# Gate and up products of a feed-forward stage: from one matmul per product to three matmuls of split operands

## The chip, the cores and the metric

The kernel runs on eight cores of one Trainium2 chip, the same program on each. Each core handles its own 128 tokens of a prompt of 1024 and one sample token, 129 columns in all. The time is that of the slowest core, in device microseconds (us). An execution is profiled in addition; its trace names the engines PE (TensorE, matmuls), PEld (the weight loads of TensorE), DVE (VectorE), ACT (ScalarE), POOL (GpSimd) and SP (the queue that starts most DMAs).

## The reference

One layer of a hybrid decoder: a mixer with two recurrences (RWKV-7 and gated linear attention), then a feed-forward network, then a last norm. The change lies in the feed-forward network alone:

```python
xn = rmsnorm(h, params['norm_ffn'][l])
gate, up = split_cols(xn @ params['ffn_w_gu'][l], (FFN_HIDDEN, FFN_HIDDEN))
h = h + ((jax.nn.silu(gate) * up) @ params['ffn_w_down'][l]).astype(h.dtype)
...
y = rmsnorm(h, params['norm_final'])
```

The model width is 1024, the hidden width 2816, and everything is in 32-bit floats.

## The kernel before

Activations lie transposed: a tile has 128 channels on the partitions and tokens along the free dimension. The width of 1024 is KT = 8 such tiles, the hidden width FT = 22, and a core's own tokens are NO = 129 columns. The program is written engine by engine, with semaphores between the engines; each engine works its instructions off in the written order.

The stages, in order of time: entry (norm of the input, low-rank inputs), four heads of gated linear attention, eight pairs of RWKV heads, and from about 950 us the part that the change touches. There the last parts of the output projection are added (`out_parts`), DVE makes the residual `H`, ACT its squares `SQ`, PE sums them over the channels (`mean_square`), ACT makes the inverse root `RS` in two instructions (`inverse_rms`), and DVE multiplies `H` by it to the normed input `X2`, eight tiles of 128 x 129.

The gate and up projections are 44 units (`UNITS`), gate and up in turn, each of 128 hidden channels. A unit's weights are a slot of 128 x 1024 floats in `UR`, 16 slots in rotation; SP loads slot u again once unit u - 16 is through. PE multiplies the unit's eight weight tiles of 128 x 128 with the eight tiles of `X2` into one of four banks. For a gate unit ACT takes the bank through Silu into `HID`; for an up unit DVE multiplies its bank into the same tile of `HID`. The down projection follows, 8 x 22 products, then a second norm and the stores.

Two types of product are used. Most, the gate and up products among them, are of type float32: one call of `nc.tensor.matmul` stands in the trace as two matmul records with a weight load each. The key and value projections (`wide`, `values`) are split: an operand a is rounded to type float32r by ACT (the high part), DVE or POOL takes a minus the rounded a (the low part, again float32r), and `split_mm` adds high x high, high x low and low x high into the same bank. Each of these three calls stands in the trace as one matmul record with one weight load. Their moving operand is 342 or 256 columns wide.

All matmuls are recorded under the line of the helper `mm`, L613.

Of the kernel before, what the change touches and what calls it, by code (L numbers as in the profile page):

```python
# [12 lines left out]
F32 = mybir.dt.float32  # L13
# [3 lines left out]
ALU = mybir.AluOpType  # L17
# [5 lines left out]
P = 128  # L23
D = 1024
# [95 lines left out]

NU, ND, NB = 16, 4, 4
UNITS = 2 * FT
OUT_GROUPS = ((0, (0, 1, 2)), (1, (3, 4, 5)), (4, (6, 7)))
# [48 lines left out]
def hybrid_step(nc, xT, xo, gains, consts, w_lo, w_glo, mu_lo, w_gla, w_gla2, glapar, w_pair, par,  # L172
                gla_s, wkv_s, w_o, w_gu, w_d, yT, shT, wkvp, glap, wkvs, glas):
    with ExitStack() as ctx:
# [16 lines left out]
        def take(n):  # L191
            nonlocal o
            s = o
            o += n + (-n % 8)
            assert o <= END, o
            return s
# [13 lines left out]
        WVH, WVL = rounded("wv_high", ws_at + 2048, 2 * D), rounded("wv_low", ws_at + 4096, 2 * D)  # L210
        WGH, WGL = rounded("wglo_high", END - 2 * D, D), rounded("wglo_low", END - D, D)
        kept = ctx.enter_context(nc.sbuf_tensor("kept", [P, PHASE], F32))
        phase = ctx.enter_context(nc.sbuf_tensor("phase", [P, END - PHASE], F32))
# [113 lines left out]
        HX = at(xo_at, KT, NO)  # L327
        H, X2, SQ = [at(take(KT * NO), KT, NO) for _ in range(3)]
        HID = at(take(FT * NO), FT, NO)
        RS = at(take(NO), NO)  # L330

        slot_loaded = [sem(f"slot{j}_loaded") for j in range(NU)]
# [64 lines left out]
        ms_rs = sem("inverse_rms_ready")  # L397
        xn2_ready = sem("ffn_input_ready")
        silu_ready, hid_ready = sem("silu_ready"), sem("hidden_ready")
# [13 lines left out]
        def _(sp):  # L413
# [104 lines left out]

            for u in range(UNITS):
                if u == NU - 2:  # L520
                    sp.wait_ge(out_done, len(OUT_GROUPS))
                if u >= NU:
                    sp.wait_ge(unit_done, u - NU + 1)
                sp.dma_start(UR[u % NU], w_gu[u // 2, :, u % 2 * D:(u % 2 + 1) * D]).then_inc(u_loaded[u % NU], 16)
                if u == NU:
                    for m in range(ND):
                        sp.dma_start(DR[m], w_d[m, :, :]).then_inc(d_loaded[m], 16)
# [3 lines left out]
            for kt in range(KT):  # L531
                sp.wait_ge(yn_ready, kt + 1)
                sp.dma_start(yT[kt, :, :], X2[:, kt, :]).then_inc(stored, 16)
            sp.wait_ge(g_stored, 32 * GH)
# [76 lines left out]
        def _(pe):  # L611
# [476 lines left out]

            def unit(u, x):
                pe.wait_ge(u_loaded[u % NU], 16 * (u // NU + 1) + LOADED_AHEAD[u % NU])  # L1090
                if u >= NB:
                    taken(u - NB)
                for kt in range(KT):
                    last = mm(bank[u % NB][:, 0:NO], UR[u % NU][:, kt * P:kt * P + P], x[:, kt, :], kt == 0, kt == KT - 1)
                last.then_inc(unit_done, 1)

# [9 lines left out]
            mean_square(0)  # L1106
            pe.wait_ge(xn2_ready, KT)
            for u in range(UNITS):
                unit(u, X2)
            for m in range(KT):  # L1110
# [11 lines left out]
        def _(act):  # L1122
# [285 lines left out]
            def inverse_rms(n):  # L1408
# [3 lines left out]
                f(RS, RS, ACT.Exp, scale=-0.5).then_inc(ms_rs, 1)  # L1412

            for m in range(KT):
                act.wait_ge(h_ready, m + 1)
                f(SQ[:, m, :], H[:, m, :], ACT.Square).then_inc(sq2, 1)
            inverse_rms(0)
            tables(SILU)
            for ft in range(FT):
                act.wait_ge(unit_done, 2 * ft + 1)  # L1420
                f(HID[:, ft, :], bank[2 * ft % NB][:, 0:NO], ACT.Silu).then_inc(silu_ready, 1)
            tables(LN_EXP)
            for m in range(KT):
# [5 lines left out]
        def _(dve):  # L1429
# [374 lines left out]
            for m in range(KT):  # L1804
                dve.wait_ge(out_done, m // 3 + 1)
                V_.scalar_tensor_tensor(H[:, m, :], bank[OUT_GROUPS[m // 3][0]][:, m % 3 * NO:(m % 3 + 1) * NO], 0.5, HX[:, m, :], ALU.mult, ALU.add
                                        ).then_inc(h_ready, 1)
            dve.wait_ge(ms_rs, 1)
            for kt in range(KT):
                V_.scalar_tensor_tensor(X2[:, kt, :], H[:, kt, :], GAINS[:, 1, kt:kt + 1], RS, ALU.mult, ALU.mult  # L1810
                                        ).then_inc(xn2_ready, 1)
            for ft in range(FT):
                dve.wait_ge(unit_done, 2 * ft + 2)
                dve.wait_ge(silu_ready, ft + 1)
                V_.tensor_tensor(HID[:, ft, :], bank[(2 * ft + 1) % NB][:, 0:NO], HID[:, ft, :], ALU.mult
                                 ).then_inc(hid_ready, 1)
            for m in range(KT):
                dve.wait_ge(down_done, m + 1)
                V_.tensor_tensor(H[:, m, :], bank[5 + m % 2][:, 0:NO], H[:, m, :], ALU.add).then_inc(y_ready, 1)  # L1819
            dve.wait_ge(ms_rs, 2)  # L1820
            for kt in range(KT):
                V_.scalar_tensor_tensor(X2[:, kt, :], H[:, kt, :], GAINS[:, 2, kt:kt + 1], RS, ALU.mult, ALU.mult
                                        ).then_inc(yn_ready, 1)
# [103 lines left out]
```

## Time and profile before

| | |
|---|---|
| median of 3 runs | 1096.06 us (1093.13 to 1099.92) |
| profiled execution | 1095.32 us |
| its span on the slowest core (core 0) | 1093.5 us, mean granted clock 0.927 |
| spans of the other cores | 1075.3 to 1087.5 us |
| busy on core 0: PE, PEld, DVE, ACT, POOL | 1006.0, 887.3, 466.1, 321.1, 146.0 us |

The span goes from the first to the last instruction of a core; a little under 2 us of the execution's time lies outside it. A matmul's duration in the trace is longer than its distance from the next one, since matmuls are pipelined; so it is the distance between the starts that tells what one costs. The granted clock is a share of 2.4 GHz; it is at one of two levels at a time, 1.00 or 0.50, and a figure in between is the mean of a stretch.

### The profile page before, as it was taken

To read this page: it belongs to the slowest core of one execution; us is meant where nothing else is said; L and a number is where in the kernel's file an instruction comes from. 1 tells how busy PE (TensorE), PEld (TensorE's weight loads), DVE (VectorE), ACT (ScalarE), POOL (GpSimd) and SP (SyncE) were. 2 spreads that over 40 slices of the span, in tenths; PEclk is the share of its full clock that TensorE was granted. 3 is DMA by queue.
4 is the path that set the end of the run, shared out by engine and by line. 5 is a ranking of instruction groups with operands and counts; after the bars stand their busy time and mean duration, and the time that the engine had idled before them with its cause. 6 is when DMAs were issued, how large, how long until landed. Compare 5 with 4: busy or idle time off the path is not lost.

```text
span 1093.5 us, 27232 instructions; the slowest of 8 cores (1075.3 to 1093.5 us)
## 1 busy us (share of the span) xinstructions
PE 1006.0 (92%) x12400; PEld 887.3 (81%) x12400; DVE 466.1 (43%) x1043; ACT 321.1 (29%) x552; POOL 146.0 (13%) x85
## 2 busy tenths in 40 slices
PE   6799999998898998999999999999989977889996
PEld 3789989898797688698688688688787777689996
DVE  0933343433354464464564554555555543310001
ACT  4452423332450430431431441431332320110010
POOL 0300000001031211211311311311320310000000
PEclk9899999999899899899899899899899899599998
DMA  8320313122121111111221130130232066069751
GB/s 254 124 59 25 107 31 100 55 58 56 48 38 40 62 27 41 62 27 41 62 37 32 61 64 4 61 66 3 65 81 80 12 175 209 11 229 298 264 188 44
DMA packets 74516, 90.23 MB, mean 83 GB/s; under 512 B 54160, under 2 KB 57440, under 8 KB 72224
## 3 DMA queue, kind: packets, MB, share of 16 engines
q1 hardware_dynamic: 73456, 86.37, 27.5%
q0 software_dynamic: 944, 2.11, 0.7%
q8 instruction: 98, 1.61, 0.6%
q14 instruction: 18, 0.15, 0.0%
HBM read 80.06 MB, written 8.40 MB: 81 GB/s over the span
## 4 chain that ended last, share of the span: by engine, by line
PE 76%; DVE 8%; DMA 6%; issue 4%; ACT 3%; SPq 1%; DVEq 0%; ACTq 0%
PE bank L613 75%; DMA kept<-in_w_gu 2%; DMA gram_relay<-phase 1%; ACT phase L1129 1%; DMA phase<-in_w_glo 1%; DMA phase<-gram_relay 1%; DVE phase L1613 1%; PE bank L923 1%; DVE phase L1608 1%; DVE phase L1483 1%; ACT L1125 1%; SPq L422 1%; PE bank L899 0%; DVE phase L1775 0%; DVE phase L1624 0%
## 5 line engine op out<-in xcount | busy, mean ns | idle before, releaser
L613 PEld LDWEIGHTS bank<-phase 64*64 64x64 f32 (+2 forms) x4504 | 175.8, 141 | 80.8 <-issue 44.8
L613 PE MATMUL bank<-phase 64*64 64x64 f32 (+3 forms) x4504 | 218.6, 234 | 14.7 <-issue 4.5
L613 PE MATMUL bank<-phase,kept 64*64 64x64 f32 (+2 forms) x2368 | 214.5, 266 | 11.2 <-DMA kept<-in_consts 6.8
L613 PEld LDWEIGHTS bank<-phase,kept 64*64 64x64 f32 (+1 forms) x2368 | 182.9, 169 | 27.4 <-issue 8.0
L613 PE MATMUL bank<-x_parts,wk_high 128*128 128x342 f32 x624 | 155.8, 333 | 14.1 <-DVE x_parts L1467 9.6
L613 PE MATMUL bank<-kept 128*128 128x129 f32 (+3 forms) x752 | 147.7, 334 | 12.4 <-DVE phase L1483 3.2
L613 PEld LDWEIGHTS bank<-kept 128*128 128x128 f32 (+1 forms) x752 | 106.3, 205 | 29.3 <-issue 6.7
L613 PEld LDWEIGHTS bank<-x_parts,wk_high 128*128 128x128 f32 x624 | 107.3, 192 | 19.1 <-issue 10.2
L1129 ACT ACTIVATE phase<-bank,kept 128x342 f32<-128x342 f32 (+2 forms) x120 | 62.2, 535 | 181.4 <-PE bank L613 177.6
L613 PE MATMUL bank<-kept,phase 64*64 64x64 f32 (+2 forms) x2072 | 93.3, 232 | 23.8 <-issue 23.4
L613 PEld LDWEIGHTS bank<-kept,phase 64*64 64x64 f32 (+2 forms) x2072 | 86.3, 147 | 27.9 <-issue 26.3
L613 PE MATMUL bank<-x_parts,wv_high 128*128 128x342 f32 x384 | 102.0, 349 | 0.0
L613 PE MATMUL bank<-wv_high,x_parts 128*128 128x256 f32 (+1 forms) x544 | 100.3, 284 | 1.7 <-ACT phase L1209 1.7
L613 PE MATMUL bank<-x_parts,wk_low 128*128 128x342 f32 x312 | 101.2, 324 | 0.0
L1129 ACT ACTIVATE phase<-phase 128x1025 f32<-128x1025 f32 (+4 forms) x93 | 76.3, 835 | 64.8 <-DVE phase L1819 37.7
L1129 ACT ACTIVATE phase<-bank 128x512 f32<-128x512 f32 (+1 forms) x102 | 45.3, 478 | 145.9 <-PE bank L613 94.6
L613 PEld LDWEIGHTS bank<-wv_high,x_parts 128*128 128x128 f32 (+1 forms) x544 | 80.9, 182 | 3.6 <-ACT phase L1209 2.1
L613 PE MATMUL bank<-wv_low,x_parts 128*128 128x256 f32 (+1 forms) x288 | 79.2, 280 | 0.0
L1624 DVE SCALAR_TENSOR_TENSOR phase<-bank,phase 128x64 f32<-128x64 f32 x128 | 35.9, 281 | 80.1 <-PE bank L613 79.0
L613 PEld LDWEIGHTS bank<-x_parts,wv_high 128*128 128x128 f32 x384 | 64.6, 194 | 5.4 <-issue 0.5
L613 PE MATMUL bank<-x_parts,wv_low 128*128 128x342 f32 x192 | 62.2, 324 | 0.0
L613 PEld LDWEIGHTS bank<-x_parts,wk_low 128*128 128x128 f32 x312 | 60.0, 192 | 0.0
(149 smaller groups left out, 947.7 us busy)
## 6 DMA issues: line engine op xcount, KB each, us to landing
kept<-in_w_gu SPq DMA_DIRECT2D x44, 512.0 KB, 18.8
kept<-in_w_pair SPq DMA_DIRECT2D x32, 512.0 KB, 5.3
kept<-in_w_d SPq DMA_DIRECT2D x8, 1408.0 KB, 9.8
kept<-in_w_gla SPq DMA_DIRECT2D x8, 1024.0 KB, 6.6
phase<-in_xT SPq DMA_DIRECT2D x8, 513.0 KB, 10.0
kept<-in_w_gla SPq DMA_DIRECT2D x8, 512.0 KB, 6.6
gram_relay<-phase SPq DMA_DIRECT2D x16, 256.0 KB, 3.9
kept<-in_w_o SPq DMA_DIRECT2D x8, 512.0 KB, 5.6
```

The costliest lines, as they stand in the source:

```text
L422: sp.dma_start(GPAR, glapar[:, :]).then_inc(par_loaded, 16)
L613: return nc.tensor.matmul(out, lhsT, rhs, start=start, stop=stop)
L923: last = nc.tensor.transpose(bank[TOKENS_BANK[m]][:, c * P:(c + 1) * P], src[:, (4 * (m % 2) + c) * P:(4 * (m % 2) + c + 1) * P], IDF)
L1125: nc.scalar.add_instruction(mybir.InstLoadActFuncSet(name=nc.get_next_instruction_name(), act_func_set_id=which, ins=[], outs=[]))
L1129: return nc.scalar.activation(out, in_, func, bias=bias, scale=scale)
L1483: ins = V_.scalar_tensor_tensor(dst[:, c0:c0 + m], bank[b][:, 0:m], rest, t0[:, c0:c0 + m], ALU.mult, ALU.add)
L1608: V_.scalar_tensor_tensor(K, K, par1(P_KK), EM, ALU.mult, ALU.mult).then_inc(kk_ready, 1)
L1613: V_.tensor_tensor(AR0, K[:, 0:T].rearrange("p (c t) -> p c t", t=CR), EP[:, :, 0:CR], ALU.mult).then_inc(ar_ready, 1)
L1624: V_.scalar_tensor_tensor(SS[(c + 1) % 2], bank[3][:, 0:HD], DC[:, c:c + 1], NS[:, c, :], ALU.mult, ALU.add).then_inc(s_ready, 1)
```

## The change

The gate and up products become split products, as in the key and value projections. ACT rounds each unit's weights to their high part (`part_high`), DVE takes the low part (`part_low`); both lie in four slots (`NSPLIT`), so that unit u + 4 can be split once unit u is through. The normed input is split likewise, tile by tile (`x2_hi`, `x2_low`), with a column of zeros behind its 129, which makes 130. A loaded slot of `UR` is free once its low part is made. The first four units are now worked off together, tile by tile of the input; the others one after the other, as before.

```diff
+        ff_at = PHASE + 6136
+        F_X = rounded("ffn_x_parts", ff_at, 2 * KT, NO + 1)
+        F_XH, F_XL = F_X[:, 0:KT, :], F_X[:, KT:2 * KT, :]
+        F_W = rounded("ffn_weight_parts", ff_at + 2080, 2 * NSPLIT, D)
+        F_WH, F_WL = F_W[:, 0:NSPLIT, :], F_W[:, NSPLIT:2 * NSPLIT, :]
...
                 if u >= NU:
-                    sp.wait_ge(unit_done, u - NU + 1)
+                    sp.wait_ge(f_lo, u - NU + 1)
...
-            def unit(u, x):
-                pe.wait_ge(u_loaded[u % NU], 16 * (u // NU + 1) + LOADED_AHEAD[u % NU])
-                if u >= NB:
-                    taken(u - NB)
-                for kt in range(KT):
-                    last = mm(bank[u % NB][:, 0:NO], UR[u % NU][:, kt * P:kt * P + P], x[:, kt, :], kt == 0, kt == KT - 1)
-                last.then_inc(unit_done, 1)
+            def unit(u, kts=range(KT)):
+                if kts[0] == 0:
+                    pe.wait_ge(f_lo, u + 1)
+                    if u >= NB:
+                        taken(u - NB)
+                for kt in kts:
+                    k = slice(kt * P, kt * P + P)
+                    last = split_mm(bank[u % NB][:, 0:NO + 1], F_WH[:, u % NSPLIT, k], F_WL[:, u % NSPLIT, k], F_XH[:, kt, :],
+                                    F_XL[:, kt, :], kt == 0, kt == KT - 1)
+                if kts[-1] == KT - 1:
+                    last.then_inc(unit_done, 1)
...
-            pe.wait_ge(xn2_ready, KT)
-            for u in range(UNITS):
-                unit(u, X2)
+            for kt in range(KT):
+                pe.wait_ge(x2_lo, kt + 1)
+                for u in range(NB):
+                    unit(u, (kt,))
+            for u in range(NB, UNITS):
+                unit(u)
...
+            def part_high(u):
+                if u < UNITS:
+                    act.wait_ge(u_loaded[u % NU], 16 * (u // NU + 1) + LOADED_AHEAD[u % NU])
+                    if u >= NSPLIT:
+                        act.wait_ge(unit_done, u - NSPLIT + 1)
+                    nc.scalar.copy(F_WH[:, u % NSPLIT, :], UR[u % NU]).then_inc(f_hi, 1)
+
+            act.wait_ge(merged, NP)
+            act.wait_ge(s_stored, 16 * NP)
+            part_high(0)
             for m in range(KT):
                 act.wait_ge(h_ready, m + 1)
                 f(SQ[:, m, :], H[:, m, :], ACT.Square).then_inc(sq2, 1)
+            for u in range(1, NSPLIT):
+                part_high(u)
             inverse_rms(0)
             tables(SILU)
+            for kt in range(KT):
+                act.wait_ge(xn2_ready, kt + 1)
+                nc.scalar.copy(F_XH[:, kt, :], X2[:, kt, :]).then_inc(x2_hi, 1)
+
             for ft in range(FT):
                 act.wait_ge(unit_done, 2 * ft + 1)
                 f(HID[:, ft, :], bank[2 * ft % NB][:, 0:NO], ACT.Silu).then_inc(silu_ready, 1)
+                part_high(2 * ft + NSPLIT)
+                part_high(2 * ft + NSPLIT + 1)
...
+            def part_low(u):
+                if u < UNITS:
+                    dve.wait_ge(f_hi, u + 1)
+                    V_.tensor_tensor(F_WL[:, u % NSPLIT, :], UR[u % NU], F_WH[:, u % NSPLIT, :].bitcast(F32), ALU.subtract
+                                     ).then_inc(f_lo, 1)
...
+            for u in range(NSPLIT):
+                part_low(u)
+            step(V_.memset(X2[:, :, NO:NO + 1], 0.0))
             dve.wait_ge(ms_rs, 1)
             for kt in range(KT):
-                V_.scalar_tensor_tensor(X2[:, kt, :], H[:, kt, :], GAINS[:, 1, kt:kt + 1], RS, ALU.mult, ALU.mult
+                V_.scalar_tensor_tensor(X2[:, kt, 0:NO], H[:, kt, :], GAINS[:, 1, kt:kt + 1], RS, ALU.mult, ALU.mult
                                         ).then_inc(xn2_ready, 1)
+                if kt:
+                    x2_low(kt - 1)
+            x2_low(KT - 1)
             for ft in range(FT):
                 dve.wait_ge(unit_done, 2 * ft + 2)
                 dve.wait_ge(silu_ready, ft + 1)
                 V_.tensor_tensor(HID[:, ft, :], bank[(2 * ft + 1) % NB][:, 0:NO], HID[:, ft, :], ALU.mult
                                  ).then_inc(hid_ready, 1)
+                part_low(2 * ft + NSPLIT)
+                part_low(2 * ft + NSPLIT + 1)
```

How the instructions stand on PE from the last part of the output projection on, before the change. A row is line, operation, output and inputs by the program's names, and the shape that is moved; x8 is eight alike in a row, each of them one call (two records in the trace for float32, one for a split product). The weights are in `kept`, the input in `phase`.

```order
L613 MATMUL bank4<-kept 128x129 x2
L613 MATMUL bank7<-phase,kept 128x129 x8
L613 MATMUL bank0<-phase,kept 128x129 x8
L613 MATMUL bank1<-phase,kept 128x129 x8
L613 MATMUL bank2<-phase,kept 128x129 x8
L613 MATMUL bank3<-phase,kept 128x129 x8
```

And with the change, from the same place on (the helper's line is L623 now); the four rows of three stand there eight times, and then the rows of 24 begin:

```order
L623 MATMUL bank4<-kept 128x129 x2
L623 MATMUL bank7<-phase,kept 128x129 x8
L623 MATMUL bank0<-ffn_x_parts,ffn_weight_parts 128x130 x3
L623 MATMUL bank1<-ffn_x_parts,ffn_weight_parts 128x130 x3
L623 MATMUL bank2<-ffn_x_parts,ffn_weight_parts 128x130 x3
L623 MATMUL bank3<-ffn_x_parts,ffn_weight_parts 128x130 x3
...
L623 MATMUL bank0<-ffn_x_parts,ffn_weight_parts 128x130 x24
```

A unit has 24 calls where it had eight, and the first four units end together.

On ACT, from the squares of the residual to the second Silu, before:

```order
L1129 ACTIVATE kept<-kept 128x129
L1129 ACTIVATE phase<-phase 128x129 x8
L1129 ACTIVATE phase<-bank,kept 128x129
L1129 ACTIVATE phase<-phase 128x129
L1125 ACT_TABLE_LOAD
L1129 ACTIVATE phase<-bank 128x129 x22
```

And with the change (CAST rows are the roundings):

```order
L1146 ACTIVATE kept<-kept 128x129
L1436 CAST ffn_weight_parts<-kept 128x1024
L1146 ACTIVATE phase<-phase 128x129 x8
L1436 CAST ffn_weight_parts<-kept 128x1024 x3
L1146 ACTIVATE phase<-bank,kept 128x129
L1146 ACTIVATE phase<-phase 128x129
L1142 ACT_TABLE_LOAD
L1450 CAST ffn_x_parts<-phase 128x130 x8
L1146 ACTIVATE phase<-bank 128x129
L1436 CAST ffn_weight_parts<-kept 128x1024 x2
```

Three of the four first roundings now stand between the squares and the inverse root, and two behind each Silu.

On DVE, from the end of the mixer's merge on, before:

```order
L1658 TENSOR_TENSOR kept<-kept 128x129
L1806 SCALAR_TENSOR_TENSOR phase<-bank,kept 128x129 x8
L1810 SCALAR_TENSOR_TENSOR phase<-phase,kept 128x129 x8
L1815 TENSOR_TENSOR phase<-bank,phase 128x129 x22
L1819 TENSOR_TENSOR phase<-bank,phase 128x129 x8
```

And with the change:

```order
L1693 TENSOR_TENSOR kept<-kept 128x129
L1841 SCALAR_TENSOR_TENSOR phase<-bank,kept 128x129 x8
L1846 TENSOR_TENSOR ffn_weight_parts<-kept,ffn_weight_parts 128x1024 x4
L1855 MEMSET phase 128x8
L1858 SCALAR_TENSOR_TENSOR phase<-phase,kept 128x129 x2
L1851 TENSOR_TENSOR ffn_x_parts<-phase,ffn_x_parts 128x130
...
L1866 TENSOR_TENSOR phase<-bank,phase 128x129
L1846 TENSOR_TENSOR ffn_weight_parts<-kept,ffn_weight_parts 128x1024 x2
```

Four subtractions of 1024 columns stand between the residual and the normed input, and two behind each product of gate and up.

## Rows read from the trace of the kernel before

**Rows 1.** The page's chain that ended last, share of the span by line.

```profile
PE bank L613 75%; DMA kept<-in_w_gu 2%; DMA gram_relay<-phase 1%; ACT phase L1129 1%; DMA phase<-in_w_glo 1%; DMA phase<-gram_relay 1%; DVE phase L1613 1%; PE bank L923 1%; DVE phase L1608 1%; DVE phase L1483 1%; ACT L1125 1%; SPq L422 1%; PE bank L899 0%; DVE phase L1775 0%; DVE phase L1624 0%
```

**Rows 2.** Busy time by stretch (us), slowest core; (x) counts instructions.

```profile
core 0: us, PE busy (x) PEld busy (x) DVE busy (x) ACT busy (x) POOL busy (x), PEclk, DMA share, GB/s
42.00:56.00 14.00, 14.00 (x91) 14.00 (x90) 12.13 (x9) 7.19 (x7) 2.07 (x2) 1.00 0.04 1
118.00:119.00 1.00, 1.00 (x11) 1.00 (x10) 0.97 (x2) 0.32 (x1) 0.00 (x0) 1.00 0.94 262
120.00:140.00 20.00, 20.00 (x171) 20.00 (x170) 3.33 (x9) 5.61 (x14) 0.00 (x0) 1.00 0.12 38
604.00:605.00 1.00, 1.00 (x10) 0.81 (x9) 0.57 (x3) 0.68 (x1) 0.00 (x0) 1.00 0.06 16
930.00:950.00 20.00, 18.02 (x117) 12.96 (x116) 5.39 (x20) 1.99 (x5) 1.11 (x2) 0.52 0.04 16
962.00:965.00 3.00, 2.83 (x13) 2.83 (x14) 0.12 (x1) 0.00 (x0) 0.00 (x0) 0.50 0.00 0
970.00:1030.00 60.00, 59.85 (x536) 59.66 (x535) 4.97 (x17) 4.46 (x16) 0.00 (x0) 1.00 1.00 325
```

**Rows 3.** Order of time, 954 to 970 us: start, length, engine, instruction, [idle before].

```profile
954.76 0.71 ACT L1129 ACTIVATE phase<-phase 128x129 f32<-128x129 f32 x3 [3.84 <-DVE phase L1806]
...
955.98 1.37 ACT L1129 ACTIVATE phase<-phase 128x129 f32<-128x129 f32 x5 [0.51 <-DVE phase L1806]
...
956.27 2.87 PE L613 MATMUL bank<-phase,kept 128*128 128x129 f32 x16
...
956.51 0.49 DVE L1806 SCALAR_TENSOR_TENSOR phase<-bank,kept 128x129 f32<-128x129 f32 x2 [0.17 <-PE bank L613]
959.18 0.37 ACT L1129 ACTIVATE phase<-bank,kept 128x129 f32<-128x129 f32 x1 [1.83 <-PE bank L613]
...
959.92 2.20 DVE L1810 SCALAR_TENSOR_TENSOR phase<-phase,kept 128x129 f32<-128x129 f32 x8 [2.92 <-ACT phase L1129]
...
962.17 23.05 PE L613 MATMUL bank<-phase,kept 128*128 128x129 f32 x192 [3.04 <-DVE phase L1810]
965.61 0.28 ACT L1129 ACTIVATE phase<-bank 128x129 f32<-128x129 f32 x1 [4.42 <-PE bank L613]
...
969.18 0.28 ACT L1129 ACTIVATE phase<-bank 128x129 f32<-128x129 f32 x1 [3.29 <-PE bank L613]
```

**Rows 4.** Order of time: float32 records of one and of 64 columns, their loads.

```profile
118.37 0.53 PEld L613 LDWEIGHTS bank<-phase 128*128 128x128 f32 x4
118.48 0.50 PE L613 MATMUL bank<-phase 128*128 128x1 f32 x4
118.82 0.30 PEld L613 LDWEIGHTS bank<-wv_high,x_parts 128*128 128x128 f32 x2
...
604.32 0.30 PEld L613 LDWEIGHTS bank<-kept,phase 128*128 128x128 f32 x2
604.53 0.30 PEld L613 LDWEIGHTS bank<-phase,kept 128*128 128x128 f32 x2
```

**Rows 5.** Order of time: split records, and two of their loads after a pause.

```profile
57.77 0.28 PE L613 MATMUL bank<-wv_high,x_parts 128*2 128x256 f32 x1
...
59.61 0.40 PE L613 MATMUL bank<-wv_high,x_parts 128*128 128x256 f32 x2
...
462.75 0.30 PEld L613 LDWEIGHTS bank<-x_parts,wv_high 128*128 128x128 f32 x2
463.01 0.19 PEld L613 LDWEIGHTS bank<-x_parts,wv_low 128*128 128x128 f32 x1
```

**Rows 6.** Instructions on a split weight, count: least, median, greatest length in ns.

```profile
L1136 ACT CAST wk_high<-kept x12: 1035/1057/1057, 59.3 to 796.3; 128x1024 fp32r<-128x1024 f32 x12
L1447 DVE TENSOR_TENSOR wk_low<-kept,wk_high x4: 1215/1218/1225, 60.3 to 220.9; 128x1024 fp32r<-128x1024 f32 x4
```

More of the change, by code:

```diff
@@ L121 @@
 NU, ND, NB = 16, 4, 4
+NSPLIT = 4
 UNITS = 2 * FT
@@ L327, in hybrid_step @@
         HX = at(xo_at, KT, NO)
-        H, X2, SQ = [at(take(KT * NO), KT, NO) for _ in range(3)]
+        H, SQ = [at(take(KT * NO), KT, NO) for _ in range(2)]
+        X2 = at(take(KT * (NO + 1)), KT, NO + 1)
         HID = at(take(FT * NO), FT, NO)
         RS = at(take(NO), NO)
+        assert o <= ff_at
         slot_loaded = [sem(f"slot{j}_loaded") for j in range(NU)]
@@ L397, in hybrid_step @@
         ms_rs = sem("inverse_rms_ready")
-        xn2_ready = sem("ffn_input_ready")
+        xn2_ready, x2_hi, x2_lo = sem("ffn_input_ready"), sem("ffn_input_high_ready"), sem("ffn_input_low_ready")
+        f_hi, f_lo = sem("ffn_weights_high_ready"), sem("ffn_weights_low_ready")
         silu_ready, hid_ready = sem("silu_ready"), sem("hidden_ready")
@@ L532, in _ @@
                 sp.wait_ge(yn_ready, kt + 1)
-                sp.dma_start(yT[kt, :, :], X2[:, kt, :]).then_inc(stored, 16)
+                sp.dma_start(yT[kt, :, :], X2[:, kt, 0:NO]).then_inc(stored, 16)
             sp.wait_ge(g_stored, 32 * GH)
@@ L1807, in _, with x2_low @@
                                         ).then_inc(h_ready, 1)
+            def part_low(u):
[3 more added lines that the diff above has]
+                                     ).then_inc(f_lo, 1)
+            def x2_low(kt):
+                dve.wait_ge(x2_hi, kt + 1)
+                V_.tensor_tensor(F_XL[:, kt, :], X2[:, kt, :], F_XH[:, kt, :].bitcast(F32), ALU.subtract).then_inc(x2_lo, 1)
+            for u in range(NSPLIT):
+                part_low(u)
+            step(V_.memset(X2[:, :, NO:NO + 1], 0.0))
             dve.wait_ge(ms_rs, 1)
             for kt in range(KT):
-                V_.scalar_tensor_tensor(X2[:, kt, :], H[:, kt, :], GAINS[:, 1, kt:kt + 1], RS, ALU.mult, ALU.mult
+                V_.scalar_tensor_tensor(X2[:, kt, 0:NO], H[:, kt, :], GAINS[:, 1, kt:kt + 1], RS, ALU.mult, ALU.mult
                                         ).then_inc(xn2_ready, 1)
+                if kt:
+                    x2_low(kt - 1)
+            x2_low(KT - 1)
             for ft in range(FT):
@@ L1821, in _ @@
             for kt in range(KT):
-                V_.scalar_tensor_tensor(X2[:, kt, :], H[:, kt, :], GAINS[:, 2, kt:kt + 1], RS, ALU.mult, ALU.mult
+                V_.scalar_tensor_tensor(X2[:, kt, 0:NO], H[:, kt, :], GAINS[:, 2, kt:kt + 1], RS, ALU.mult, ALU.mult
                                         ).then_inc(yn_ready, 1)
```

1 line of the change is left out of this document (added).

## The prediction

> **What bounds the kernel now.** I read the page first, then the busy shares by stage, then the order of time around the edit. On the page TensorE (PE) carries three quarters of the chain that ended last, all through the helper that records every matmul [rows 1]; that is an average over stages, so the stage of the edit has to be read by itself. In the table by stage, from 970 to 1030 us PE and its weight loads are both busy without a gap at a granted clock of 1.00, VectorE (DVE) and ScalarE (ACT) under a tenth of the time, and the DMA engines all of it [rows 2]. In the order of time PE waits once around the edit: 3.04 us for the normed input, before the first gate product at 962.17 us [rows 3]. So the feed-forward stage is a PE stream: what a product costs on PE is what the stage costs, and the work on ACT and DVE is covered as long as PE needs more than they do.
>
> What one record costs now: the Silu instructions on ACT follow PE, one for two units, at 965.61 and again at 969.18 us [rows 3]. Two units are 16 products of two records each, so a record takes 3.57 / 32 = 0.1116 us; 536 records in 59.85 us [rows 2] give the same. Gate and up are 44 x 8 = 352 products, 704 records, 78.6 us.
>
> **The change, part by part.** The whole sum is made against the profiled execution's 1095.3 us; the median of the three runs is 0.7 above it.
>
> *Records.* Each product becomes three records of 130 columns: 1056 in place of 704. What such a record costs no row shows, since the narrowest split record in the trace moves 256 columns. Two kinds of cost can set it: the columns that are moved, and the load of its 128 x 128 weights, which is done anew for each record (the page has as many loads as matmuls). The load can be seen alone where hardly anything is moved: four records of one column at 118.48 us, with weights of 128 x 128, have their loads at 118.37 and the next ones at 118.82, 0.112 us apiece; records of 64 columns at 604 us have theirs 0.105 us apart [rows 4]. All this at full clock [rows 4]. That is the pace of today's 129-column records too. And a split weight loads no faster: two of them in a row after a pause, at 462.75 us, last 0.30 us where one lasts 0.19, so the second comes 0.11 behind [rows 5]. Hence I take 0.1116 us for the new record as well: 1056 x 0.1116 = 117.8 us, **39.3 us more**. Lower end 0.108 (between the 0.105 and the 0.112): 114.0, or 35.4 more. Upper end the 256-column split record, 20.0 us / 171 = 0.117 [rows 5]: 123.6, or 45.0 more; it bounds a record of half as many columns from above, unless it is worked off in several passes (a rival). The 0.112 is nearest because it has the same weights and fewer columns. That the columns alone would be cheap is seen in the same group: 256 columns over two-column weights take (59.61 - 57.77) / 16 = 0.115 us, hardly less than over 128, so there it was the columns; at 130 the load takes over.
>
> *The way to the first record.* ACT casts one weight before the squares of the residual (free: it waits 3.84 us ahead of them, though the cast must wait for the merge) and three behind them, ahead of the two instructions of the inverse root. The squares end at 957.35; three casts of 1.05 [rows 6] end at 960.5, where today the root starts at 959.18 [rows 3]. DVE ends the residual at 957.0 and then takes four subtractions of 1.22 [rows 6], each behind its cast: the last ends at about 962.1. Only then come the input's multiplications (2.20 / 8 = 0.275 each), today from 959.92. Two of them, a cast and a subtraction of 130 columns, about 0.3 each, and PE starts at 963.3 instead of 962.17: **1.1 us more** (0.5 to 1.6). The rest of the input follows at 0.6 us per tile, under the 12 records (1.34 us) that PE has for each in the new order.
>
> *Clock at the start.* PE pauses today from 959.14 to 962.17 [rows 3], and the first 13 records run at a clock of 0.50, 2.83 / 13 = 0.218 us each [rows 2]. The longer pause will leave it at half too, and the stretch at half should be about twice as long: **1.4 us more** (0 to 2.8; the rival below is its far end).
>
> *A hole behind the first four units.* Their last records now end almost together. Unit 4 needs slot 0 of the parts: Silu (0.28), cast (1.05), subtraction (1.22) and three handovers of about 0.1 after unit 0, 2.85 us; PE has only the 9 records of units 1 to 3 in between, 1.0 us. **1.9 us more** (0.5 to 2.9). From then on ACT needs 0.28 + 2 x 1.05 = 2.4 us for two units, DVE 0.29 + 2 x 1.22 = 2.7, PE 48 x 0.1116 = 5.4, so both are covered; the cover would be gone below 0.057 us a record.
>
> *At nothing.* SP's queue keeps its order; a slot is now waited for by its subtraction instead of its unit's end, so loads can start earlier, at about 958 us instead of behind the first unit. Today the loads take the DMA engines whole from 970 to 1030 [rows 2], and PE, busy for 59.85 of those 60 us, hardly waits; a stage that is 40 us longer needs them later. The larger input tile, the other buffer addresses, the memset of one column (0.1) and the down projection change nothing on the path: the last unit's product is needed only by the 22nd record pair of the down projection, as today.
>
> Sum: 39.3 + 1.1 + 1.4 + 1.9 = 43.7 on 1095.3 is 1139.0, and 1139.7 by the median. Ends: 36.4 and 52.3.
>
> One rule weighed against the rows: the clock stands at 1.00 from 970 to 1030, with PE busy throughout [rows 2]. The Trainium skill's page "TensorE: Matmul & The Clock Gate", section "Seeing it yourself", says that from three cores of a die in dense matmuls on, the die is held at 13/16 of the clock. By that rule the records would take an estimated 117.8 x 16 / 13 = 145 us and the sum 1166; the trace does not show it in this stage, and it gets a chance under 0.01.
>
> **The rivals.**
>
> *The weights come in behind the moving columns* (the side that is not slower). Then a record costs its columns. From 14.0 us / 91 = 0.154 at 342 columns and 0.117 at 256 [rows 5] a line leads to 0.063 at 130: 66.5 us, 12.1 less, and with some 4 us for start and hole the time is about 1088, within 1% of before. It decides from the point at which a load takes less than 0.074 us (78.6 / 1056). For it: the split records so far do show their columns, and a load of few columns was never tried with this type. Against it: the pair of loads 0.11 apart [rows 5] is this very type. The Trainium skill's page "TensorE: Matmul & The Clock Gate", section "Back-to-back issue gap", gives about 81 ns for a sustained stream of load and matmul at 128 columns; by that estimate 85.5 us and about 1106. The single-column rows speak against that figure for these weights. Chance 0.08.
>
> *The clock stays at half.* The stream starts at half, after a pause, and moves fewer columns in the same time than today's. At 0.218 a record [rows 2] all 1056 take 230 us, and the time is about 1250. For it: from 930 to 950 us the clock stood at 0.52 though PE counts as busy for 18.0 of 20 us [rows 2]. Against it: there the weight loads were busy 13 of 20 us and each step waited for DVE, while the new stream never waits; today it rose to full within 2.8 us. Chance 0.08.
>
> *A narrow split record is worked off in several passes*, like a whole product without a split. At 2 x 0.1116 each, 1056 take 236 us, 157 more: about 1255. No row has one so narrow; 256 and 342 columns show a single pass. Chance 0.04.
>
> That the change is not what it says can be excluded: the built program has 1056 matmuls of 130 columns where 352 of 129 stood.
>
> **How the numbers follow.** The forecast has 0.80, and its own range is 1132 to 1149. That alone holds about 0.77, so the range goes a little further on both sides, to loads partly hidden (0.102 us a record, 1129) and to one more stretch of some 20 us at half clock (1160). One per cent, 11 us, is about what a measurement of this kernel can tell from no change: slower has the forecast and the two dear rivals, and a little of the first; same has most of the first rival; faster only what of it lies under 1085.
>
> **What would show it.** 24 records of a unit in 2.68 us, so Silu instructions 5.36 us apart; loads busy all the time, at a distance of 0.11; a first record at about 963; a pause of some 2 us on PE after the 96th record; clock 1.00 after at most 7 us. Wrong would be: a distance of 0.06 to 0.08 (first rival), 0.22 with clock 0.50 (second) or 0.22 with clock 1.00 (third); or PE waiting for DVE in every unit, which would mean that the subtractions are far slower than today's.

## The result and the profile after

The change makes the kernel slower by 13.6%: 1242.41 us (median of four executions, 1241.98 to 1244.45) against 1097.26 us (four, 1093.13 to 1099.92), a ratio of 1.136 with a 95% interval of 1.131 to 1.141. The forecast was 1139, in a range that ended at 1160. The time is that of the second rival, the clock that stays at half (about 1250, chance 0.08). Executions in which one die ran at a lower clock than the other are left out of every comparison here.

From the profile page of the kernel after the change: the row of the granted clock in 40 slices (in tenths), the chain by line that answers to [rows 1], and the groups of the new records and their loads (busy us, mean ns of one, then idle us and what ended most of it):

```profile
PEclk9899999998989998989899899997995555555589
...
PE bank L623 81%; ACT phase L1146 1%; DMA phase<-in_xT 1%; PE bank L933 1%; DMA gram_relay<-phase 1%; DVE phase L1643 1%; DVE phase L1648 1%; DVE phase L1518 1%; DMA phase<-gram_relay 1%; ACT L1142 1%; PE bank L909 0%; PE bank L897 0%; DVE phase L1810 0%; DVE phase L1659 0%; DVE ffn_weight_parts L1846 0%
...
L623 PE MATMUL bank<-ffn_x_parts,ffn_weight_parts 128*128 128x130 f32 x1056 | 225.8, 415 | 4.5 <-DVE ffn_x_parts L1851 3.8
L623 PEld LDWEIGHTS bank<-ffn_x_parts,ffn_weight_parts 128*128 128x128 f32 x1056 | 225.4, 333 | 4.9 <-DVE ffn_x_parts L1851 4.0
```

The fives at the end of the clock's row are the feed-forward stage, and the records cost 225.8 / 1056 = 0.2138 us each where 0.1116 was forecast. Busy shares by stretch on the slowest core, the view of [rows 2]:

```profile
core 3: us, PE busy (x) PEld busy (x) DVE busy (x) ACT busy (x) POOL busy (x), PEclk, DMA share, GB/s
950.00:960.00 10.00, 6.16 (x33) 5.96 (x32) 7.52 (x17) 7.90 (x17) 0.00 (x0) 0.67 0.48 126
960.00:970.00 10.00, 10.00 (x47) 10.00 (x48) 3.01 (x13) 1.80 (x6) 0.00 (x0) 0.50 1.00 312
...
1000.00:1050.00 50.00, 50.00 (x236) 50.00 (x236) 12.79 (x15) 11.29 (x15) 0.00 (x0) 0.50 0.32 105
1150.00:1190.00 40.00, 40.00 (x189) 40.00 (x189) 5.70 (x8) 6.36 (x9) 0.00 (x0) 0.50 0.00 1
...
1186.20:1190.40 4.20, 4.20 (x21) 4.20 (x22) 0.29 (x1) 0.00 (x0) 0.00 (x0) 0.50 0.00 0
1191.00:1235.00 44.00, 38.67 (x347) 38.48 (x345) 4.53 (x16) 3.17 (x10) 0.00 (x0) 1.00 0.43 140
```

PE and its loads are busy 50.00 of 50 us, and the granted clock is 0.50 (1.2 GHz) all the same, from the first record to the last. It rises at about 1190.6 us, 4.4 us into the down projection, whose records are float32 with 129 columns. All eight cores show this: half clock for 229 to 232 us. Before the change the same view had a mean of 1.00 from 970 to 1030 us [rows 2]. It is not the loads from memory: in the last row of the stage the DMA engines stand still.

Order of time around the first records (start, length, [idle before]), which answers to [rows 3]:

```profile
957.11 0.36 ACT L1146 ACTIVATE phase<-bank,kept 128x129 f32<-128x129 f32 x1
...
959.96 20.74 PE L623 MATMUL bank<-ffn_x_parts,ffn_weight_parts 128*128 128x130 f32 x96 [3.84 <-DVE ffn_x_parts L1851]
...
978.82 0.28 ACT L1146 ACTIVATE phase<-bank 128x129 f32<-128x129 f32 x1 [15.98 <-PE bank L623]
...
981.35 3.89 PE L623 MATMUL bank<-ffn_x_parts,ffn_weight_parts 128*128 128x130 f32 x17 [0.64 <-DVE ffn_weight_parts L1846]
```

The pause ahead of the stream is 3.84 us where it was 3.04, and behind the first four units PE waits 0.64 us for the next split weight. From this the difference adds up. Stream: 225.8 against 80.0 (704 x 0.1116 and 1.4 for its first 13 records at half), 145.8. Pause 0.8, hole 0.6, and 4.4 us of the down projection at half, 2.2. Together 149.4. The slowest core is another one now and got to the stage 3.0 us earlier (first record at 959.96 where core 0 with the longer pause would have had 962.97), so 146.4; the spans differ by 1240.4 - 1093.5 = 146.9.

So nearly all of the loss is a clock that stays low under a stream with hardly a gap. Two questions follow: is the forecast's price of a record right at full clock, and what keeps the clock down?

### The profile page after: what moved, and what is told of

The parts are those of the page before. It is cut to its first block, busy times and chain, and to the rows that moved or that the text cites. A ratio compares the mean times of both kernels' runs of the same rounds, so it can differ in the third digit from the quotient of the medians.

```text
span 1240.4 us, 28083 instructions; the slowest of 8 cores (1222.8 to 1240.4 us)
## 1 busy us (share of the span) xinstructions
PE 1144.8 (92%) x12752; PEld 1030.7 (83%) x12752; DVE 525.0 (42%) x1096; ACT 366.8 (30%) x604; POOL 145.7 (12%) x85
## 4 chain that ended last, share of the span: by engine, by line
PE 83%; DVE 7%; issue 4%; ACT 3%; DMA 2%; POOL 0%; SPq 0%; DVEq 0%; ACTq 0%
PE bank L623 81%; ACT phase L1146 1%; DMA phase<-in_xT 1%; PE bank L933 1%; DMA gram_relay<-phase 1%; DVE phase L1643 1%; DVE phase L1648 1%; DVE phase L1518 1%; DMA phase<-gram_relay 1%; ACT L1142 1%; PE bank L909 0%; PE bank L897 0%; DVE phase L1810 0%; DVE phase L1659 0%; DVE ffn_weight_parts L1846 0%
## 5 line engine op out<-in xcount | busy, mean ns | idle before, releaser
L623 PEld LDWEIGHTS bank<-phase 64*64 64x64 f32 (+2 forms) x4504 | 174.2, 139 | 86.6 <-issue 44.0
L623 PE MATMUL bank<-phase 64*64 64x64 f32 (+3 forms) x4504 | 216.9, 233 | 24.2 <-DVE phase L1659 12.6
L623 PE MATMUL bank<-ffn_x_parts,ffn_weight_parts 128*128 128x130 f32 x1056 | 225.8, 415 | 4.5 <-DVE ffn_x_parts L1851 3.8
L623 PEld LDWEIGHTS bank<-ffn_x_parts,ffn_weight_parts 128*128 128x128 f32 x1056 | 225.4, 333 | 4.9 <-DVE ffn_x_parts L1851 4.0
L623 PE MATMUL bank<-x_parts,wk_high 128*128 128x342 f32 x624 | 154.5, 331 | 14.3 <-issue 9.8
L623 PE MATMUL bank<-kept 128*128 128x129 f32 (+3 forms) x752 | 142.6, 327 | 10.6 <-DVE phase L1518 3.2
L623 PE MATMUL bank<-phase,kept 64*64 64x64 f32 (+3 forms) x1664 | 135.4, 262 | 8.5 <-DMA kept<-in_consts 6.9
L623 PEld LDWEIGHTS bank<-kept 128*128 128x128 f32 (+1 forms) x752 | 104.7, 202 | 26.8 <-issue 6.3
L623 PEld LDWEIGHTS bank<-phase,kept 64*64 64x64 f32 (+1 forms) x1664 | 105.0, 160 | 24.4 <-issue 7.8
L623 PEld LDWEIGHTS bank<-x_parts,wk_high 128*128 128x128 f32 x624 | 106.5, 191 | 19.0 <-issue 10.3
L623 PE MATMUL bank<-kept,phase 64*64 64x64 f32 (+2 forms) x2072 | 90.4, 227 | 21.1 <-issue 20.7
L623 PEld LDWEIGHTS bank<-kept,phase 64*64 64x64 f32 (+2 forms) x2072 | 83.4, 142 | 25.2 <-issue 23.5
L623 PE MATMUL bank<-x_parts,wv_high 128*128 128x342 f32 x384 | 104.2, 355 | 0.0
L623 PE MATMUL bank<-wv_high,x_parts 128*128 128x256 f32 (+1 forms) x544 | 100.3, 284 | 1.6 <-ACT phase L1226 1.6
L623 PE MATMUL bank<-x_parts,wk_low 128*128 128x342 f32 x312 | 100.4, 322 | 0.0
L623 PEld LDWEIGHTS bank<-wv_high,x_parts 128*128 128x128 f32 (+1 forms) x544 | 80.9, 182 | 3.5 <-ACT phase L1226 2.0
L623 PE MATMUL bank<-wv_low,x_parts 128*128 128x256 f32 (+1 forms) x288 | 79.2, 280 | 0.0
L1866 DVE TENSOR_TENSOR phase<-bank,phase 128x129 f32<-128x129 f32 x22 | 6.4, 293 | 171.5 <-PE bank L623 171.5
L623 PEld LDWEIGHTS bank<-x_parts,wv_high 128*128 128x128 f32 x384 | 66.3, 198 | 5.5 <-issue 0.5
```

The costliest lines, as they stand in the source:

```text
L623: return nc.tensor.matmul(out, lhsT, rhs, start=start, stop=stop)
```

## The experiments

**1. A start at full clock.** Twenty float32 products that nobody reads fill the pause in front of the stream.

```diff
             mean_square(0)
+            for n in range(20):
+                mm(bank[6][:, 0:NO], ONES, SQ[:, 0, :], True, True)
             for kt in range(KT):
```

> Twenty float32 products nobody reads stand in the pause ahead of the first unit, so that the stream of split products begins at full clock. Theory A (the stream cannot raise the clock, but would hold it; the pause alone decided): clock 1.00 from the first record on, records 0.107 to 0.112 us apart, 1133 to 1142 us. Theory B (this stream cannot hold the clock either, whatever it begins at): the clock falls to 0.50 inside the stage and stays there, records 0.213 apart, 1240 to 1246 us.

Measured: 1230.7 us (1226.8 to 1230.9), ratio 1.120 (1.112 to 1.129). The time is nearer to theory B, but neither theory came as stated. Busy shares on the slowest core, and PE in the order of time:

```profile
957.00:967.00 10.00, 10.00 (x93) 10.00 (x91) 2.21 (x10) 1.55 (x6) 0.00 (x0) 1.00 1.00 349
967.00:970.00 3.00, 1.45 (x11) 1.30 (x10) 2.22 (x3) 3.00 (x6) 0.00 (x0) 0.85 1.07 383
970.00:1000.00 30.00, 30.00 (x143) 30.00 (x142) 8.02 (x10) 6.78 (x10) 0.00 (x0) 0.50 0.71 233
1100.00:1150.00 50.00, 50.00 (x236) 50.00 (x235) 12.80 (x15) 11.34 (x15) 0.00 (x0) 0.50 0.00 1
```

```profile
956.88 10.92 PE L623 MATMUL bank<-ffn_x_parts,ffn_weight_parts 128*128 128x130 f32 x96
969.36 6.03 PE L623 MATMUL bank<-ffn_x_parts,ffn_weight_parts 128*128 128x130 f32 x27 [1.55 <-DVE ffn_weight_parts L1848]
```

The first 96 records ran at full clock (1.00), 10.92 / 96 = 0.114 us each. Then came the hole behind the first four units, at full clock now 1.55 us of idle, 1.83 from record to record. On every core the clock fell within 4 us of the start of this hole and stayed at half for 205 to 208 us. So the hole is a suspect, and a stream that has fallen does not rise again.

**2. Twice the columns.** The moving operand is widened to 256 columns. The sums of the columns behind the first 130 are read by nobody, the input's buffer is one tile longer for them, and PE waits for all eight input tiles before it begins.

```diff
...
-                    last = split_mm(bank[u % NB][:, 0:NO + 1], F_WH[:, u % NSPLIT, k], F_WL[:, u % NSPLIT, k], F_XH[:, kt, :],
-                                    F_XL[:, kt, :], kt == 0, kt == KT - 1)
+                    xh, xl = [F_FLAT[:, j * (NO + 1):j * (NO + 1) + 256] for j in (kt, KT + kt)]
+                    last = split_mm(bank[u % NB][:, 0:256], F_WH[:, u % NSPLIT, k], F_WL[:, u % NSPLIT, k], xh,
+                                    xl, kt == 0, kt == KT - 1)
...
-                pe.wait_ge(x2_lo, kt + 1)
+                pe.wait_ge(x2_lo, KT)
...
```

> Each split record moves 256 columns in place of 130; the columns past 130 are the neighbouring tiles' and their sums are not read. All tiles of the input are awaited before the first record, which adds about 4 us. Theory 1 (the moved columns decide the clock; type and loads do not): clock 0.50 for a few us, then 1.00, records 0.117 apart, 1145 to 1153 us. Theory 2 (loads one behind the other, or the split type, keep the clock at half): 256 columns at half clock take 0.213 too, so nothing changes but the start: 1242 to 1250 us.

Measured: 1150.0 us (1148.2 to 1152.3), ratio 1.047 (1.042 to 1.052). Theory 1 holds.

```profile
970.00:980.00 10.00, 9.59 (x60) 9.59 (x61) 0.29 (x1) 0.03 (x1) 0.00 (x0) 0.71 1.00 382
980.00:1100.00 120.00, 118.51 (x996) 118.30 (x995) 51.50 (x61) 46.96 (x63) 0.00 (x0) 1.00 0.39 129
```

The same 1056 loads, twice the columns, and the kernel is over 90 us faster than the change: on every core the clock rises from half to full 3.6 to 6.0 us after the first record (0.71 is the mean of both), and a hole of 1.77 us from record to record, in the second row, does not bring it down. So it is not the number of loads nor the traffic nor the work on ACT and DVE that keeps the clock low.

**3. Fewer columns in float32.** The kernel before, with 65 of the 129 columns moved for seven of the eight tiles of each unit (the other columns of gate and up get a wrong sum, so part of the computation is left out). No splitting, no split type, 704 records.

```diff
+                    n = 65 if kt else NO
-                    last = mm(bank[u % NB][:, 0:NO], UR[u % NU][:, kt * P:kt * P + P], x[:, kt, :], kt == 0, kt == KT - 1)
+                    last = mm(bank[u % NB][:, 0:n], UR[u % NU][:, kt * P:kt * P + P], x[:, kt, 0:n], kt == 0, kt == KT - 1)
```

> The kernel before, its float32 gate and up products moving 65 of 129 columns in seven of eight input tiles (the other columns are left out there). A float32 record passes its columns twice, so it moves as much as a split record of 130, over the same kind of weights. Theory 1 (the moved columns decide): cores that begin the stage at half clock stay there, records 0.213 apart, up to 704 x 0.213 = 150 us for 78.6, 1160 to 1172 us. Theory 2 (the split type decides): the load sets the pace at full clock, records 0.112 apart, 1094 to 1099 us.

Measured: 1164.6 us (1164.5 and 1164.7), ratio 1.060 (1.052 to 1.068). Theory 1 holds. Busy shares:

```profile
960.00:970.00 10.00, 7.98 (x38) 7.98 (x38) 2.26 (x9) 1.32 (x2) 0.00 (x0) 0.57 0.49 123
970.00:1100.00 130.00, 130.00 (x610) 130.00 (x610) 5.57 (x19) 5.29 (x19) 0.00 (x0) 0.50 0.44 155
```

Half the columns, and the kernel is 67 us slower: half clock on all cores for 150 to 154 us, neighbouring records of 65 columns 0.213 us apart. So the type is not the cause either. Busy without a gap, 130.00 of 130 us, is not what raises the clock.

**4. The splitting without its products.** Weights and input are split as in the change, but PE multiplies the unsplit float32 tiles, in the change's order of units. This prices all the small terms together.

```diff
+                    sp.wait_ge(unit_done, u - NU + 1)
...
-                    last = split_mm(bank[u % NB][:, 0:NO + 1], F_WH[:, u % NSPLIT, k], F_WL[:, u % NSPLIT, k], F_XH[:, kt, :],
-                                    F_XL[:, kt, :], kt == 0, kt == KT - 1)
+                    last = mm(bank[u % NB][:, 0:NO], UR[u % NU][:, k], X2[:, kt, 0:NO], kt == 0, kt == KT - 1)
```

> All of the splitting as in the change, with its waits and the new order of the first four units, but PE multiplies the unsplit float32 operands as before. The prediction's terms for the way to the first record (0.5 to 1.6), the clock at the start (0 to 2.8) and the hole behind the first four units (0.5 to 2.9) give 1.0 to 7.3 us over the kernel before, middle 4.4: 1098 to 1105 us. The rival that the split work itself holds PE up in every unit would give 44 x 0.5 us or more: over 1115.

Measured: 1104.6 us (eight executions, 1099.1 to 1114.1), ratio 1.0066 (1.0008 to 1.0124), 7 us with an uncertainty of 6. Busy shares on the slowest core, and PE in the order of time:

```profile
960.00:970.00 10.00, 8.81 (x54) 8.81 (x55) 4.09 (x18) 2.70 (x9) 0.00 (x0) 0.66 0.00 0
970.00:980.00 10.00, 8.11 (x58) 7.92 (x57) 6.33 (x8) 6.47 (x9) 0.00 (x0) 0.83 0.79 224
980.00:1040.00 60.00, 59.45 (x529) 59.10 (x529) 42.88 (x50) 37.33 (x50) 0.00 (x0) 1.00 0.89 305
```

```profile
961.19 10.19 PE L624 MATMUL bank<-phase,kept 128*128 128x129 f32 x64 [3.64 <-DVE ffn_x_parts L1851]
973.28 11.96 PE L624 MATMUL bank<-phase,kept 128*128 128x129 f32 x90 [1.89 <-DVE ffn_weight_parts L1846]
```

The pause is 3.64 us, the hole 1.89 (2.17 from record to record). Both bring the clock down here too, on most cores for 6.8 and for 3.4 us, and both times these records bring it back. On two of the eight cores the hole did not lower the clock at all. The small terms are small, and the time lies within what was expected; what differs from the change is the stream that runs into the same pauses.

**5. Full clock without an interruption.** The pause filled with 36 products, and the units one after another from the start, so that there is no hole.

```diff
-            for kt in range(KT):
-                pe.wait_ge(x2_lo, kt + 1)
-                for u in range(NB):
-                    unit(u, (kt,))
-            for u in range(NB, UNITS):
+            for n in range(36):
+                mm(bank[6][:, 0:NO], ONES, SQ[:, 0, :], True, True)
+            pe.wait_ge(x2_lo, KT)
+            for u in range(UNITS):
                 unit(u)
```

> Full clock at the start (36 float32 products nobody reads fill the pause) and no hole: the units go one after the other from the first, behind all tiles of the input, which adds about 4 us. Theory A (the stream cannot raise the clock, but holds it as long as nothing interrupts it; in the run before, the hole of 1.83 us behind the first four units let it fall): clock 1.00 through the stage, records 0.107 to 0.112 apart, 1135 to 1146 us. Theory B (the stream cannot hold the clock for long in any case): it falls to 0.50 within some 10 to 20 us without any hole, 1225 to 1245 us.

Measured: 1135.8 us (1131.3 to 1147.3), ratio 1.041 (1.030 to 1.051). Theory A holds. Busy shares on the slowest core, and the group of the new records (busy us, mean ns, idle us):

```profile
978.00:988.00 10.00, 10.00 (x93) 10.00 (x91) 2.56 (x3) 3.47 (x5) 0.00 (x0) 1.00 0.99 333
1000.00:1050.00 50.00, 50.00 (x450) 50.00 (x449) 24.80 (x29) 21.04 (x28) 0.00 (x0) 1.00 0.67 232
1050.00:1095.00 45.00, 45.00 (x406) 45.00 (x404) 18.59 (x23) 17.79 (x24) 0.00 (x0) 1.00 0.00 1
```

```profile
L623 PE MATMUL bank<-ffn_x_parts,ffn_weight_parts 128*128 128x130 f32 x1056 | 118.1, 275 | 0.0
```

The very records of the change, at clock 1.00 on all cores to the last one: 118.1 us, 0.1118 each, where the prediction had 117.8. Against its own order without the fill (next) that is 107 us. A fast clock is held, where a slow one is not left.

**6. The plain order alone**, as above without the 36 products.

> The change with its units in plain order, behind all tiles of the input, and nothing in the pause: no hole, but a start at half clock. Both theories expect half clock through the stage, records 0.213 apart, and a start some 4 us later with 0.6 us of the hole saved: 1243 to 1248 us. A time of 1140 to 1150 would mean that the order of the first units, not the start, kept the clock at half.

Measured: 1242.4 us (1242.3 and 1242.4), ratio 1.137 (1.124 to 1.149), just below what both theories had. Busy shares:

```profile
970.00:1100.00 130.00, 130.00 (x611) 130.00 (x611) 33.26 (x39) 28.13 (x37) 0.00 (x0) 0.50 0.41 131
1100.00:1180.00 80.00, 80.00 (x377) 80.00 (x377) 18.20 (x22) 16.19 (x22) 0.00 (x0) 0.50 0.00 1
```

No hole at all, a pause of 6.8 to 8.1 us ahead, and 232 us at half on all cores. The order of units does not matter by itself; the pause ahead of the stream is enough. The late start of experiment 2, a pause of 7.3 us, is not what raised the clock there either, since here the stream begins as late and stays at half.

**7. One hole in a stream at full clock.** Experiment 5 with one wait in the middle of the stream.

```diff
             for u in range(UNITS):
+                if u == 22:
+                    pe.wait_ge(f_lo, u + 3)
                 unit(u)
```

> The kernel with the filled pause and the units one after another (1135.8 us, clock 1.00 throughout), with one wait put into the stream: ahead of unit 22, that is behind 528 of the 1056 records, PE waits until unit 24 is split, an estimated 0.3 + 1.22 + 0.2 = 1.7 us behind the end of unit 21. Theory 1 (one pause of about that length is enough to lose full clock, and this stream does not win it back): the first 528 records stand 0.112 us apart, the other 528 0.213 us, 53 us more: 1187 to 1197 us. Theory 2 (an established stream survives a pause; it is the start that decides): half clock for a few us at most, 1136 to 1145 us.

Measured: 1196.2 us (1192.9 and 1199.5), ratio 1.087 (1.079 to 1.095). The median is inside what theory 1 had, one of the two executions 2.5 us above; theory 2 is out by over 45 us. Busy shares on the slowest core, and PE in the order of time:

```profile
985.00:1030.00 45.00, 45.00 (x405) 45.00 (x405) 21.70 (x26) 19.15 (x25) 0.00 (x0) 1.00 0.75 268
1034.00:1039.00 5.00, 3.48 (x26) 3.39 (x26) 2.56 (x3) 1.05 (x1) 0.00 (x0) 0.87 0.66 229
1039.00:1139.00 100.00, 100.00 (x471) 100.00 (x470) 23.33 (x28) 20.72 (x28) 0.00 (x0) 0.50 0.05 15
```

```profile
1035.61 9.66 PE L623 MATMUL bank<-ffn_x_parts,ffn_weight_parts 128*128 128x130 f32 x53 [1.51 <-DVE ffn_weight_parts L1847]
```

One idle time of 1.51 us (1.79 from record to record), after some 60 us at full clock, and the rest of the stage runs at half, on all eight cores for 113 to 116 us. That hole is the only difference from experiment 5, and it costs between 50 and 60 us: the medians are 60 us apart, the ratios to the kernel before, which was measured beside each of the two, 0.047 or 51 us.

**8. The change's own order, both pauses filled**, 36 products ahead of the stream and 9 in the hole.

```diff
             mean_square(0)
+            for n in range(36):
+                mm(bank[6][:, 0:NO], ONES, SQ[:, 0, :], True, True)
             for kt in range(KT):
...
+            for n in range(9):
+                mm(bank[6][:, 0:NO], ONES, SQ[:, 0, :], True, True)
             for u in range(NB, UNITS):
```

> The order of the change kept (the first four units together), with both pauses filled: 36 float32 products nobody reads ahead of the stream, and 9 more (18 records, 2.0 us) where the hole of 1.83 us stood. Theory 1 (it was the hole that took the clock): 1.00 on all cores to the end of the stream, all 1056 records 0.112 us apart, 1132 to 1148 us. Theory 2 (the order of the first four units, or the start itself, takes it): half clock from about the 96th record on, 1225 to 1235 us.

Measured: 1136.8 us, from a single execution and so without an interval; the kernel before took 1098.4 to 1101.9 beside it. Theory 1 holds. Busy shares on the slowest core, and PE in the order of time:

```profile
963.00:974.00 11.00, 11.00 (x102) 11.00 (x100) 0.29 (x1) 0.83 (x2) 0.00 (x0) 1.00 0.99 312
974.00:976.00 2.00, 2.00 (x21) 2.00 (x19) 1.58 (x2) 2.00 (x4) 0.00 (x0) 1.00 1.06 344
976.00:1080.00 104.00, 104.00 (x934) 104.00 (x933) 49.60 (x59) 42.49 (x57) 0.00 (x0) 1.00 0.44 146
...
1091.00:1099.00 8.00, 8.00 (x62) 8.00 (x62) 0.29 (x1) 0.31 (x1) 0.00 (x0) 0.81 0.83 315
1100.00:1104.00 4.00, 4.00 (x38) 4.00 (x38) 0.00 (x0) 0.31 (x1) 0.00 (x0) 1.00 0.80 282
```

```profile
973.98 2.22 PE L623 MATMUL bank<-phase,kept 128*128 128x129 f32 x18
```

The 18 records stand where the hole stood in experiment 1, and on all cores the clock stays at 1.00 to the last split record (the last two rows are the down projection). With experiment 7 this settles that the hole is a cause of the fall, and its filling a remedy.

**9. Two records for a product.** The high weights are multiplied once with high and low input side by side (260 columns), the low weights with the high input (130): 704 loads as before the change. DVE adds the two halves.

```diff
...
+                    mm(bank[u % NB][:, 0:2 * NO + 2], F_WH[:, u % NSPLIT, k], F_BOTH[:, kt, :], kt == 0, False)
+                    last = mm(bank[u % NB][:, 0:NO + 1], F_WL[:, u % NSPLIT, k], F_XH[:, kt, :], False, kt == KT - 1)
...
+                V_.tensor_tensor(SQ[:, ft % 4, :], gate[:, 0:NO], SQ[:, 4 + ft % 2, :], ALU.add).then_inc(h_ready, 1)
...
```

> The high weights multiply both parts of the input in one record of 260 columns, the low weights the high part in one of 130; DVE adds the two halves of a bank. Two loads for a product in place of three, all three terms kept. Theory 1 (columns decide the clock, loads the floor of a record): clock 1.00 after some us, 0.119 + 0.107 to 0.112 = 0.226 to 0.231 us a product, as much as float32 (0.223): 1098 to 1106 us. Theory 2 (the type or the loads keep the clock at half): 0.43 a product, 1165 to 1176 us.

Measured: 1110.9 us (1109.1 to 1111.9), ratio 1.015 (1.005 to 1.026), some 5 us above what was expected. Busy shares, and a line of the waits (us in total, times, longest):

```profile
1000.00:1050.00 50.00, 46.35 (x382) 44.59 (x381) 43.09 (x83) 26.50 (x36) 0.00 (x0) 1.00 0.50 173
```

```profile
PE bank L625 <- DVE ffn_weight_parts L1848: 6.8, 15, 2.6
```

The clock rises here without any filling, and PE's two records take the 0.23 us expected (a median of 0.231 from 1000 to 1050 us). The miss is the cover: DVE is busy 43.09 of 50 us with the subtractions and the added sums, and PE waits for it 15 times, 6.8 us, 2.6 of them in the hole. Of the versions that multiply split operands this is the fastest, and it is still not faster than the kernel before.

## Why the prediction was wrong

*What bounds the stage* was right: PE, by its loads. *The price of a record* was right at full clock, 0.1118 in experiment 5 for 0.1116, and so was its reason: the load sets it, not 130 columns and not several passes. But that price held only at the clock at which its rows were taken. In the change a record cost 0.2138. The records alone, put at 39.3 us more, would be 39.5 at full clock (118.1 for 78.6); together with the clock at the start, put at 1.4, they came to 145.8, so the error lies in the second term. (The rows behind the prediction's 20.0 / 171 and 14.0 / 91 are those of [rows 2], where it names [rows 5].)

*The step that failed* is "Clock at the start": 1.4 us more, 0 to 2.8. It took the stretch at half from the records of [rows 2], 13 float32 records of 129 columns after which the clock rose, and made it about twice as long for the longer pause. It should have asked whether this stream raises the clock at all. It doesn't: 225.8 us at half in place of 118.1, and 2.2 us lost in the down projection on top, 109.9 us in all. Less the 1.4 that the kernel before loses already, that is 108.5 us more where 1.4 more was forecast. The prediction had the mechanism as its second rival, with the right place and nearly the right time, and gave it 0.08 for two reasons that the runs take away. That "the new stream never waits" is true after the hole and doesn't matter (experiments 3 and 6: no gap, half clock). That "today it rose to full within 2.8 us" is true of the records of today alone: with 65 of their 129 columns the same float32 stream doesn't rise either (experiment 3), and with 256 the split one does (experiment 2). That the stream moves fewer columns was written down as a reason for, and 930 to 950 us at 0.52 with PE busy for 18.0 of 20 us [rows 2] was the row for it. The row of the start was also that of one core: in the kernel before, the same pause of about 3.0 us lowered the clock on cores 0, 1 and 2, and on the other five the stage ran at 1.00 from its first record on.

*The way to the first record*, 1.1 us more: 3.84 - 3.04 = 0.8 between the slowest cores, within its range of 0.5 to 1.6. *The hole*, 1.9 us: 1.55 idle and 1.83 between records at full clock in experiment 1, 1.89 and 2.17 in experiment 4, so the working was right; in the change itself only 0.64, since at half clock PE takes twice as long over units 1 to 3 and covers more. What the step didn't see is that such a hole has a second price: in a stream at full clock it costs the clock of the rest (experiment 7, 50 to 60 us for half the stream). *At nothing* was right for ACT, DVE and the loads: they cause no other wait of PE, neither in the change nor at full clock (0.0 us idle over 1056 records in experiment 5). It was not quite right for the down projection, which inherits the half clock (2.2 us).

*The other rivals.* Loads hidden behind the columns (0.063 a record) fell in experiment 5. The Trainium skill's page "TensorE: Matmul & The Clock Gate", section "Back-to-back issue gap", has about 81 ns for a load and a matmul of 128 columns; these weights took 112 at full clock, so here the trace differs. Several passes, 0.22 at clock 1.00, fell by the same row.

*The rule of 13/16* had a chance under 0.01 for this stage. With eight cores in the stage at once the gate and up records ran at 1.00 (118.1 us in experiment 5, likewise experiment 8), so there it was right to leave it out. In the down projection of experiment 8 the row from 1091 to 1099 us stands at 0.81. All eight cores have such stretches, of 4 to 15 us, between stretches at 1.00 with the products still going on (1100 to 1104 us). So 0.81 is there a level of its own beside 1.00 and 0.50, and not the mean of a stretch. It costs an estimated 3 us at most (15 x 3/16). The Trainium skill's page "TensorE: Matmul & The Clock Gate", section "Seeing it yourself", has that level of 13/16, held while the load lasts: the trace agrees with the level and not with how long it is held.

The Trainium skill's page "TensorE: Matmul & The Clock Gate", section "Why this matters for your kernels", advises to keep TensorE busy continuously for its clock and to avoid idle gaps. As the profile counts busy, the first was not enough here (50.00 of 50 us at 0.50). The second points the same way as experiments 7 and 8: a gap of 1.51 us, shorter than those that the page warns of, was enough to lose the clock, and a filled gap kept it.

Three things stay open. Why one stream raises the clock and another does not is not in the trace: the runs show which rose and which did not, and no more. Why a pause lowers the clock on some cores and not on others, in the kernel before and in experiment 4, is open too; in experiment 3 the kernel's pause of 3.0 us was followed by a fall on all eight, on four of them about 2 us into the stream. And holes shorter than 1.5 us were not tried.

## What to carry to other kernels

Before you multiply a record's price by a new count, ask at which granted clock the price was measured and whether the new stream gets to that clock by itself; a busy PE row says nothing of it. A split that trades few long records for many short ones can lose it, so where the columns are few, join operands to wider records, leave no pause ahead of or inside the stream, or fill it with products. And even at full clock three loads for a product cost 118 us where two cost 79: where the load sets the pace, it is the number of loads that has to fall.

## What was not expected of the hardware

- A stream of split records of 130 columns has two lasting paces. It ran 1056 records at clock 1.00 (0.112 us each) when it began at 1.00 and nothing interrupted it, and 1056 at 0.50 (0.214) when it began behind a pause of 3.5 us or more (the least of the eight cores). One idle time of 1.51 us moved it from the first to the second for the rest of the stage, half clock for 113 to 116 us.
- PE and its loads at 100% busy say nothing of the clock: 130.00 of 130 us at 0.50 in experiment 3, 104.00 of 104 at 1.00 in experiment 8.
- At half clock the records of 65 and of 130 columns stood the same 0.213 us apart, 1.9 times the 0.112 of records of one, 129 and 130 columns at full clock. Where the load of the weights sets the pace, half the clock costs nearly half the pace.
- A hole of about 2 us does different things to different streams: float32 records of 129 columns lost the clock for 3.4 us on six of eight cores (experiment 4), split records of 256 columns kept it (experiment 2), split records of 130 lost it for the rest of the stage (experiments 1 and 7).
